# A second slot table for the streamed weights, with a gate group and a set of transposes moved

**Trace summary.** One profiled execution on the slowest core, in us unless ns is written; L12 is line 12 of the kernel. 1 busy time (PEld: TensorE's weight loads), 2 busy tenths in 40 slices (PEclk: granted clock), 3 DMA queues, 4 the chain that ended last, 5 costly groups with the idle time before them and its releaser, 6 DMA issues.

```text
span 416.8 us, 4656 instructions; the slowest of 8 cores (414.7 to 416.8 us)
## 1 busy us (share of the span) xinstructions
PE 405.4 (97%) x1910; PEld 335.0 (80%) x1910; DVE 230.1 (55%) x243; ACT 246.6 (59%) x229; POOL 56.3 (14%) x99
## 2 busy tenths in 40 slices
PE   8999999999999999999999989989999999999994
PEld 7887888888888888888888768878888888888673
DVE  2797986495696239457145141542515639364762
ACT  4694679556995387792467827474576317206611
POOL 0003680020020101002401112012000100000000
PEclk9999999999999999999999999999999999999998
DMA  7974929558259467525798996867935318726201
GB/s 207 322 233 156 191 52 227 133 102 300 58 87 215 148 151 168 127 58 109 208 189 242 220 260 163 226 112 216 246 83 151 66 36 253 252 103 205 98 0 50
DMA packets 11109, 66.94 MB, mean 161 GB/s; under 512 B 1616, under 2 KB 1616, under 8 KB 4944
## 3 DMA queue, kind: packets, MB, share of 16 engines
q0 software_dynamic: 7488, 50.33, 50.4%
q1 hardware_dynamic: 3456, 16.30, 12.4%
q10 hardware_dynamic: 144, 0.00, 0.0%
HBM read 66.11 MB, written 0.52 MB: 160 GB/s over the span
## 4 chain that ended last, share of the span: by engine, by line
PE 88%; DMA 9%; ACT 1%; issue 1%; DVE 0%; DVEq 0%; SPq 0%; ACTq 0%
PE prod L1328 29%; PE prod L1340 21%; PE mix L1389 10%; PE mix L1340 7%; PE prod L1275 6%; DMA hi<-pairs 5%; PE prod L1521 4%; DMA lo<-pairs 3%; PE mix L1328 3%; PE prod L1516 2%; PE prod L1414 2%; PE mix L1427 1%; DMA R<-xT 1%; PE mix L1405 1%; PE mix L1398 1%
## 5 line engine op out<-in xcount | busy, mean ns | idle before, releaser
L1328 PE MATMUL prod<-xh,hi 128*128 128x512 f32 x208 | 81.3, 391 | 0.0
L1328 PE MATMUL prod<-xh,lo 128*128 128x512 f32 x208 | 81.0, 389 | 0.0
L1328 PE MATMUL prod<-xl,hi 128*128 128x512 f32 x208 | 80.9, 389 | 0.0
L562 ACT ACTIVATE lo<-hi 128x2048 fp32r<-128x2048 f32 x22 | 41.8, 1908 | 43.6 <-DMA hi<-pairs 43.6
L1340 PE MATMUL prod<-hi,xh 128*128 128x512 f32 x128 | 50.5, 394 | 0.0
L1340 PE MATMUL prod<-lo,xh 128*128 128x512 f32 x128 | 49.9, 390 | 0.0
L1340 PE MATMUL prod<-hi,xl 128*128 128x512 f32 x128 | 49.8, 389 | 0.0
L1328 PEld LDWEIGHTS prod<-xh,lo 128*128 128x128 f32 x208 | 39.0, 188 | 8.2
L1328 PEld LDWEIGHTS prod<-xh,hi 128*128 128x128 f32 x208 | 39.1, 188 | 8.0
L1328 PEld LDWEIGHTS prod<-xl,hi 128*128 128x128 f32 x208 | 39.1, 188 | 8.0
L419 POOL DMA_DIRECT2D lo<-pairs x22 | 19.0, 881 | 130.5 <-ACT lo L562 130.5
(11 more groups left out here) (236 smaller groups left out, 727.7 us busy)
## 6 DMA issues: line engine op xcount, KB each, us to landing
hi<-pairs POOLq DMA_DIRECT2D x22, 1024.0 KB, 8.1
lo<-pairs POOLq DMA_DIRECT2D x22, 1024.0 KB, 9.7
WO<-w_out SPq DMA_DIRECT2D x4, 2048.0 KB, 10.7
gwh<-gates POOLq DMA_DIRECT2D x4, 512.0 KB, 8.5
gwl<-gates POOLq DMA_DIRECT2D x4, 512.0 KB, 6.1
raw<-pairs SPq DMA_DIRECT2D x3, 512.0 KB, 16.3
XC<-xT SPq DMA_DIRECT2D x3, 512.0 KB, 13.0
I<-xT SPq DMA_DIRECT2D x2, 512.0 KB, 8.6
```

Of the source, the lines that this page charges most:

```text
L562: A(lo[i][:], hi[i][:], ACT.Copy, scale=-1.0).then_inc(minus_high, 1)
L1328: ins = M(product(g)[:, half * HALF:(half + 1) * HALF], w[:, i % 2, k], u[:, half, k], start=(first and k == 0), stop=(last and k == KD - 1))
```

**Old kernel.**

- device time, median of 3 runs: 421.49 us (421.34 to 422.41)
- the profiled execution's own time: 418.54 us
- span of the slowest core (core 5); all cores: 416.8 us; 414.7 to 416.8 us
- TensorE matmuls busy: 405.4 us, 97% of the span
- VectorE / ScalarE / GpSimd busy: 230.1 / 246.6 / 56.3 us
- loads into `hi`, from issue to landing, median: 8.1 us
- loads into `lo`, from issue to landing, median: 9.7 us
- granted TensorE clock, all cores: 0.992 to 1.000

**Computes.**

```python
u = rmsnorm(h, pre_norm_w)
p = jnp.einsum('bsd,de->bse', u, w_in)            # 1024 x 1024 x 6144
lru_x, lru_gate, q, f_raw, v, hgrn_gate = jnp.split(p, split_at, axis=-1)
xc = causal_depthwise_conv(lru_x, conv_w, conv_b)
y_lru = rg_lru(xc, ...) * jax.nn.silu(lru_gate)
f = lb + (1.0 - lb) * jax.nn.sigmoid(f_raw)
o = hgrn2_chunked(silu(q), 1.0 - f, v, log(f))    # 8 heads, state 128 x 128 each
y_hgrn = rmsnorm(o, hgrn_gnorm_w) * silu(hgrn_gate)
y = concatenate([y_lru, y_hgrn], -1) @ w_out
out = h + rmsnorm(y, post_norm_w)
```

**Modification.** The pairs from the 15th on get other slots: `q6` and `q7` take the slots of `q4` and `q5`, and `F2` takes that of `F0`. Gate group 2 (`q4`, `q5`) moves from behind slab 1 and the first transposed keys to a place ahead of slab 1. The values tiles 2 and 3 are computed with the first half of the contraction for both tiles and then the second half, where each tile was computed whole; the pair `V0` is given free after the first of these. The low load of `q5` is issued ahead of the high one of `F1` and of the masks. In the fifth head the transposes of the second gate come ahead of the transposed keys of head 3 and of state product 2, where they came behind both; VectorE's product with them and ScalarE's copy of the keys move with them. The order of the slabs `w_out` in memory and the places of `WOh` follow the slots.

```diff
 SLOT = [0, 1, 2, 3, 0, 1, 2, 3, 0, 1,
-        0, 1, 2, 3, 0, 1, 2, 0, 1, 3,
-        0, 1, 2, 3]
+        0, 1, 2, 3, 1, 2, 0, 1, 2, 3,
+        1, 2, 0, 3]
...
             if name == "V":
-                return (first_half_done, 1) if j == 2 else (prod_done, JOB["V", 4 * (j // 2) + 3] + 1)
+                return (prod_done, JOB["V", 2 * j + 1] + 1) if j % 2 else (first_half_done, j // 2 + 1)
...
@@ gpsimd
                 high("q", 5)
+                low("q", 5)
                 high("F", 1)
...
-                low("q", 5)
                 low("F", 1)
                 high("q", 6)
                 high("q", 7)
-                high("F", 2)
                 low("q", 6)
                 low("q", 7)
+                high("F", 2)
                 low("F", 2)
...
@@ scalar
+                minus_part("q", 5)
                 gate_sigmoid(0)
-                minus_part("q", 5)
...
-                    if h:
+                    if h and h != 4:
                         keys_by_token(h - 1)
                     forget_gate(h)
...
+                    elif h == 4:
+                        keys_by_token(3)
                     hist_decay(h)
-                    if h == 1:
+                    if h == 0:
                         minus_part("q", 6)
                         minus_part("q", 7)
+                    elif h == 1:
                         minus_part("F", 2)
...
@@ vector
                     forget(h)
+                    if h == 4:
+                        dve.wait_ge(gate_transposed, 2)
+                        TT(chunks(HGG), chunks(mix[0]), par[:, GN].unsqueeze(2).to_broadcast([P, NH, P]),
+                           ALU.mult).then_inc(hgrn_gate_ready, 1)
                     if 2 <= h < 6:
                         state(h - 2)
...
-                    if h == 4:
-                        dve.wait_ge(gate_transposed, 2)
-                        TT(chunks(HGG), chunks(mix[0]), par[:, GN].unsqueeze(2).to_broadcast([P, NH, P]),
-                           ALU.mult).then_inc(hgrn_gate_ready, 1)
-                    if h == 1:
+                    if h == 0:
                         gate_group(2)
...
@@ tensor
-                values(2)
-                values(3)
+                for half in range(2):
+                    value_tile(2, 0, [half])
+                    value_tile(2, 1, [half])
+                    value_tile(3, 0, [half])
+                    ins = value_tile(3, 1, [half])
+                    if half == 0:
+                        ins.then_inc(first_half_done, 1)
                 slab("F", 0)
                 transposed(GT[0], (gate_silu_ready, 1), (factor_squared, KD))
+                gate_group(2)
                 slab("F", 1)
                 keys_t(0, (queries_ready, 1))
-                gate_group(2)
                 slab("F", 2)
...
                 slab("F", 4)
-                keys_t(3, (keys_by_token_ready, 3))
+                transposed(GT[1], (gate_silu_ready, 2), (keys_by_token_ready, 3))
                 state(2, st0, (state_read, 2))
-                transposed(GT[1], (gate_silu_ready, 2), (keys_by_token_ready, 4))
+                keys_t(3, (hgrn_gate_ready, 1))
                 gate_group(4)
                 slab("F", 5)
-                keys_t(4, (hgrn_gate_ready, 1))
+                keys_t(4, (keys_by_token_ready, 4))
...
-                for i, nj in ((1, ("q", 10)), (0, ("q", 11)), (3, ("V", 2)), (2, ("V", 3))):
+                for i, nj in ((3, ("q", 10)), (0, ("q", 11)), (2, ("V", 2)), (1, ("V", 3))):
```

More of the change, by code:

```diff
@@ L138, in build @@
         o2h, o2l = sb("o2h", [P, T], F32R), sb("o2l", [P, T], F32R)
-        WOh = {1: sb("WOh1", [P, 4, D], F32R)}
+        WOh = {2: sb("WOh2", [P, 4, D], F32R)}
         G, YH, OT, XO = sb("G", [P, T]), sb("YH", [P, T]), sb("OT", [P, D]), sb("XO", [P, D])
@@ L183, in build @@
         sb("keep_K", [P, T])
-        WOh[2] = sb("WOh2", [P, 4, D], F32R)
+        WOh[1] = sb("WOh1", [P, 4, D], F32R)
         sb("keep_KEt", [P, (before_QO - 4 * T - 16 * D) // 4])
@@ L816, in _ @@
                 act.wait_ge(prod_done, JOB["V", 7] + 1)
+                high_out(3)
+                high_out(2)
+                act.wait_ge(state_done, NH)
                 high_out(1)
-                high_out(3)
-                act.wait_ge(state_done, NH)
-                high_out(2)
                 act.wait_ge(o_done, 1)
@@ L1224, in low_out @@
                 def low_out(n, half):
-                    i = (1, 3, 2)[n]
+                    i = (3, 2, 1)[n]
                     dve.wait_ge(wout_high, n + 1)
@@ L1509, in mean_squares @@
                     M(mix[1][:, t], ones1[:], o2s[:, t], start=True, stop=True).then_inc(mean_squares_done, 1)
-                WO_AT = {0: 0, 1: 1, 2: 3, 3: 2}
+                WO_AT = {0: 0, 1: 3, 2: 2, 3: 1}
                 def out_part(m, cs):
@@ L1588 @@
     wo = np.ascontiguousarray(np.asarray(w_out)[0].reshape(4, 4, P, D).transpose(0, 2, 1, 3))
-    wo = np.ascontiguousarray(wo[[0, 1, 3, 2]])
+    wo = np.ascontiguousarray(wo[[0, 3, 2, 1]])
     post_w = np.ascontiguousarray(np.asarray(post_norm_w))
```

**After the run.** New time over old: 1.0239, so slower.

The changed kernel takes 431.29 us against 421.95 us for the kernel before in the same measurement: ratio 1.0239, 95% interval 1.0214 to 1.0265. Forecast were 418.3 us.

What follows compares the result with a forecast made beforehand. TensorE, its matmuls filling 97% of the span, was taken as the bound, so only idle time could be won: 2.7 and 1.2 us, 3.9 us on core 5, taken as 3.2 us off for other cores; 418.3 us, range 417.2 to 420.4.

Steps and rivals of the forecast that it cites:

- two loads and a copy bring q5 in at about 205: Ahead of gate group 2: V0's slot free at about 185, q5 in at about 205, needed at 210 for a 207 start.
- a late q5: Gate group 2: q5's second load shares DMA engines with F1's first, TensorE stalls 3 to 5 us, time about 422.5 us.
- the sum: Core 5: 2.7 us from gate group 3 plus 1.2 us at the second gate's transposes, 3.9 us won.
- The first term: Gate group 3's wait for its pairs' low loads: q7 lands at about 235, wanted at about 240; all 2.7 us go.
- The second term: Second gate's transposes, waiting 1.5 us for the keys' copy: they come first, 0.3 us of wait stays, 1.2 us won.
- the wait for VectorE's product: At keys 3: 1.22 us product behind the 1.23 us forget product, mostly covered by the state product; 0.3 us of wait left.
- The other cores: Other cores have less of both waits, down to 3.0 us together; the longest, at 416.7 us of span, sets the time.

**Why the prediction was wrong.**

I forecast 418.3 us from two waits of TensorE, one of 2.7 us in gate group 3 and one of 1.5 us ahead of the second gate's transposes, and the kernel takes 431.29 us.

**The main cause.** A pair is 1 MB of weights: a high load, ScalarE's copy of it, and a low load that adds into that copy. On GpSimd the change puts the low load of the pair q5, which waits for ScalarE's copy, ahead of the high load of the pair F1, which could have left at once. GpSimd serves its queue in order, so F1's high load left at 203.3 us of the trace and not at 196.4. ScalarE's copy for F1 stands ahead of the first head's sigmoid, and its copies for q6 and q7 ahead of the second's, so ScalarE too stood still, and TensorE waited 7.4 us for the decayed keys of head 1 (keys 1), with a lowered clock behind. With this one line put back the changed kernel took 421.91 us (1.0041 of the kernel before) instead of 431.29 us (1.0239 of it), which is about 8.3 us; put alone into the kernel before, the line took that from 420.46 us to 427.76 us. A second wait in the changed kernel, 3.1 us for those of head 6 (keys 6), does not come from this line: with the line put back it was 3.8 us.

**The step that failed.** To let gate group 2 run early, q5 had to be there in time, and I checked it at both ends: the slot of V0 free at about 185, "two loads and a copy bring q5 in at about 205". I read the new queue order as a help for q5 and never asked what stood behind its low load. I named a late q5 as the way to a slower kernel, at 422.5 us, but through shared DMA engines and a stall of 3 to 5 us in gate group 2. That group waited 0.7 us for it on core 5 and 1.7 us on core 7, and q5's second load took 8.4 us beside F1's first, less than the median of 9.1 us. The damage was done to F1.

**q5's own times were off too.** Its high load left at 189.1, not 185, behind q4's low load, which waited for ScalarE's copy; it then took 11.5 us to land next to that low load, where I had counted about 8. The low part was there at 211.2 and not at 205. That is the same mistake at its small size: the time when a slot becomes free was taken for the time of the load. In the changed kernel it cost 0.7 us; with the line put back gate group 2 waited 1.5 us for q5, a term that the sum had at nothing.

**The first term, 2.7 us of gate group 3, was right as a mechanism.** I had q7 loaded from 213, there at about 235 and wanted at about 240. With the line put back its high load left at 214.8 and its low part was there at 237.1, ahead of the gate group's second half at 242, and gate group 3 did not wait. In the changed kernel it did not wait either, but there TensorE came to it 7.4 us late. The win is not whole, as 1.5 us of waiting for q5 stand in gate group 2.

**The second term, 1.2 us from the second gate's transposes, was right where it stands, but not at the end.** With these moved alone, the kernel before took 420.03 us against 420.46 us (ratio 0.9982, interval to 1.0004): the wait of 1.5 us went, and 0.2 to 2.7 us came back later on five of the eight cores, at the keys of head 6. With the other edits beside it, and F1's line put back, the wait for VectorE's product, for which I left 0.3 us, was 1.1 us on core 5 and up to 1.5 us on others: the product stood behind VectorE's decayed keys of head 3, which were over at 269.9 us, and behind the forget product.

**The sum over the two was wrong even without the main cause.** I took waits that are removed as time won. With the one line put back, core 5 ends slab 6, TensorE's product for the forget gate of head 6, at 303.1 us of the trace and not at 305.0: 2.0 us ahead, where the sum had 3.9 us, as the new waits of 1.5 and 1.1 us stand ahead of that place. At the next gate group behind it, core 5 starts at 343.8 and not at 340.2: 3.5 us behind. In between it waited 3.8 us for keys 6, and took 1.6 us more over values 4 at a lowered clock (12.54 us against 10.91). ScalarE, which makes the logarithms for these keys, stood for the first load of the pair V2, and that landed 3.7 us behind slab 6; in the kernel before it landed 0.2 us ahead of it. When the copy for V2 was moved out of the keys' way, the wait went to values 4, 4.1 us, and the time did not fall. So behind TensorE, at 97% busy, stood a chain of load, copy and load with nearly no slack. A win of 2.0 us was more than that slack, and the load itself came 1.9 us later than before. Which edit makes it late is not shown; the traces point to the high load of F2, which now leaves behind the low loads of q6 and q7.

**The other cores.** I took the two waits to be 3.0 us or more together on every core. On core 6 of the kernel before they are 1.8 us. As this core was 1.2 us shorter than the longest, the forecast does not hang on it.

**The clock.** I had no term for it. After the two waits on keys TensorE ran at a mean clock of 0.60 and 0.62 for 3.7 us each. The transposes and the state product behind the first took 3.93 us and not 2.33, the transposes and the value matmuls behind the second 13.52 us and not 11.80: 3.3 us more, on top of the 10.5 us of waiting.

**What to carry to other kernels.**

In a queue that is served in order, price a move by what stands behind it: put what can leave at once ahead of what waits for another engine, and follow each load that moves back to every engine that waits for it in its own order. A stall of the bounding engine counts as won only down to the slack of the next chain, here load, copy and second load; read when that chain's last member lands beside the moment it is wanted, before adding the stall to the sum. If a wait changes its place and not its size when the waiting instruction is moved, the data are late, and the order of the instructions is not the cause.

**What the runs showed of the hardware.**

- How long a 1 MB high load takes depended on what was beside it. All figures are of core 5. Alone it took 6.3 us (q11 in the kernel before). Beside another high load it took 7.2 us (q10 there), and 7.5 and 9.5 us (q5 and F1 there, issued together). Issued within 0.5 to 4 us behind a low load, it took 11.5 us (q5 after the change), 11.5 us (q10 with F1's load put back, with V3's high load beside it too) and 12.4 us (F3 in the kernel before, from 257.7 to 270.1). That an accumulating load is the heavier neighbour is an inference: no run changed the kind of the neighbour alone. The Trainium skill, page "DMA: Bandwidth & Descriptors", section "Issuing engines are not separate DMA queues", says that all transfers interleave on the same 16 DMA engines; the traces agree with it, as loads in flight together took longer than the 6.3 us of one alone.
- A stall of TensorE can bring the granted clock down for the next microseconds, and its length alone did not decide it. On core 5 of the changed kernel a stall of 3.1 us was followed by a mean clock of 0.62 over 3.7 us, one of 7.4 us by 0.60. With a stall of 3.8 us, in the run with F1's load put back, the 48 matmuls behind it took 12.54 us and not 10.91. In the kernel before, the waits of 0.9 and 1.9 us of core 5 left the clock at 1.00, and so did the wait for q7, 1.7 to 1.8 us, on five others. But on core 2 and core 6 the same wait, 1.9 and 1.8 us, was followed by means of 0.54 and 0.69 over 3.7 us. With the copy for V2 moved as well, a wait of 3.4 us on core 4 left the clock at 1.00. So the waits that the change was to remove already cost more than their length on some cores, which a sum of waits does not hold.
